# Sixteen instead of 32 expert columns left out of the dense expert matrix, in a one-core two-block kernel

**Profiler page.** How to read it: one execution, slowest core, us unless ns; L and a number is a source line. 1 busy time by engine, 2 the same in 40 slices (tenths; PEclk the granted TensorE clock), 3 DMA queues, 4 the chain that set the end, 5 groups by cost and what they waited for, 6 DMA issues and landing times. The chain is left out here.

```text
span 3368.8 us, 37730 instructions
## 1 busy us (share of the span) xinstructions
PE 2976.6 (88%) x14064; PEld 2398.1 (71%) x14064; DVE 2600.1 (77%) x3915; ACT 1692.1 (50%) x2761; POOL 646.5 (19%) x565
## 2 busy tenths in 40 slices
PE   8999999999999999999999999986653543699998
PEld 7998998888888888888888888842211331566766
DVE  7786767775556878786557675799889887989997
ACT  6554556554445555554435763123434776644444
POOL 0000000000000000000000000555544334356663
PEclk9999999999999999999999999998876666589999
DMA  6554555555555555555556558999999999989997
GB/s 235 163 151 154 162 173 175 173 165 200 187 184 179 186 188 188 188 188 200 185 196 224 175 183 277 341 381 420 421 416 401 426 427 425 371 336 391 402 393 287
DMA packets 428952, 885.89 MB, mean 263 GB/s; under 512 B 19068, under 2 KB 249373, under 8 KB 395233
## 3 DMA queue, kind: packets, MB, share of 16 engines
q1 hardware_dynamic: 347208, 453.16, 40.3%
q0 software_dynamic: 80544, 429.95, 31.7%
q10 hardware_dynamic: 1016, 0.35, 0.0%
HBM read 881.30 MB, written 2.10 MB: 262 GB/s over the span
## 5 line engine op out<-in xcount | busy, mean ns | idle before, releaser
L2620 DVE TENSOR_TENSOR wl<-raw,wh 128x1024 fp32r<-128x1024 f32 (+1 forms) x720 | 850.9, 1187 | 563.0 <-ACT wh L2073 561.3
L2073 ACT ACTIVATE wh<-raw 128x1024 fp32r<-128x1024 f32 (+1 forms) x720 | 740.6, 1031 | 893.9 <-PE W L1777 573.1
L1767 PE MATMUL W<-u,wh 128*128 128x512 f32 x2040 | 722.6, 397 | 0.0
L1765 PE MATMUL W<-u,wl 128*128 128x256 f32 x2176 | 603.1, 282 | 0.2 <-DVE u L2582 0.2
L3061 DVE CUSTOM_DVE_ANT_0 Ub<-Ub,W 128x2048 f32<-128x2048 f32 x227 | 514.7, 2282 | 47.2 <-DMA Ub<-in_peer_u,ids 39.1
L1767 PEld LDWEIGHTS W<-u,wh 128*128 128x128 f32 x2040 | 383.3, 188 | 88.3
L1775 PE MATMUL W<-wh,u 128*128 128x512 f32 (+1 forms) x1152 | 436.2, 379 | 1.2 <-DVE u L2980 1.0
L1777 PE MATMUL W<-wh,u 128*128 128x512 f32 (+1 forms) x1152 | 427.9, 371 | 0.0
L1776 PE MATMUL W<-wl,u 128*128 128x512 f32 (+1 forms) x1152 | 427.6, 371 | 0.0
L1765 PEld LDWEIGHTS W<-u,wl 128*128 128x128 f32 x2176 | 410.8, 189 | 6.3 <-issue 0.5
L3197 POOL DMA_INDIRECT Ub<-in_peer_u,ids x256 | 263.9, 1031 | 413.2 <-DVE dots L3061 288.2
(11 more groups left out here) (401 smaller groups left out, 4840.5 us busy)
## 6 DMA issues: line engine op xcount, KB each, us to landing
raw<-in_w_in SPq DMA_DIRECT2D x128, 1024.0 KB, 5.2
raw<-in_w_up SPq DMA_DIRECT2D x88, 1024.0 KB, 4.8
Vr<-in_peer_v SPq DMA_DIRECT2D x128, 512.0 KB
raw<-in_w_down SPq DMA_DIRECT2D x44, 1024.0 KB, 5.0
raw<-in_w_in SPq DMA_DIRECT2D x144, 256.0 KB, 3.4
raw<-in_w_out SPq DMA_DIRECT2D x32, 1024.0 KB, 5.0
raw<-in_w_proj_a SPq DMA_DIRECT2D x16, 1024.0 KB, 5.0
Wb<-in_peer_w_q SPq DMA_DIRECT2D x16, 1024.0 KB, 6.7
```

The source lines that it names most:

```text
L1765: i = q.matmul(pr[h][:, 0:T], vl, xh, start=False, stop=False)
L1767: i = q.matmul(o, vh, u[:, :, kk, :], start=False, stop=last)
L2073: q.activation(wh[:, s % NS, 0:b.half], r, ACT.Copy).then_inc(s_hi, 1)
L2620: q.tensor_tensor(wl[:, s % NS, 0:b.half], r, wh[:, s % NS, 0:b.half].bitcast(F32), SUB).then_inc(s_lo, 1)
```

**Old kernel.**

| | before |
|---|---|
| time, median of 3 | 3372.71 us (3370.61 to 3372.91) |
| the profiled execution, its time / its span | 3370.61 us / 3368.8 us |
| PE / DVE / ACT / POOL busy | 88% / 77% / 50% / 19% |
| HBM read | 881.30 MB |
| mean granted clock of TensorE | 0.932 |

**Reference program.**

```python
def peer(x, w_q, sub_keys, expert_u, expert_v):
    ...                                   # scores, top 16 of each head: ids, g
    def block(args):                      # 128 tokens
        xt, it, gt = args
        u = jnp.take(expert_u, it, axis=0)
        act = jax.nn.gelu(jnp.einsum('td,tkd->tk', xt, u)) * gt
        v = jnp.take(expert_v, it, axis=0)
        return jnp.einsum('tk,tkd->td', act, v)
    ...
    return x + peer(...)                  # then the last rms_norm
```

**Modification.** LATE goes from 32 to 16. So 112 instead of 96 columns of tile 1 go into the built matrix, and 144 instead of 160 asides are left (128 for the upper half, 16 for the lower). The spikes of tile 1 wait for 16 more weighed columns; each of the last 16 dots is planned behind two spikes instead of one of the last 32 behind one each. The schedule of the `peer_u` buffers (U_SETS) and of tile 1's one-hots is moved along, and the index vector of the late columns is written at once and is half as long.

```diff
-LATE = 32
+LATE = 16
 BUILT = 128 - LATE
...
-U_SETS = ((48, (0, 1, 2, 3)), (190, (0, 1, 2, 3, 4, 5)), (218, (0, 2, 3, 4, 5)), (256, (2, 3, 4, 5)))
+U_SETS = ((48, (0, 1, 2, 3)), (206, (0, 1, 2, 3, 4, 5)), (236, (0, 2, 3, 4, 5)), (256, (2, 3, 4, 5)))
...
-            yield lambda: self.dotted.get(U_LAST[0]) if i >= 60 else self.dotted.get(U_LAST[1]) if i >= 56 else from_dot(184 + i - 32)
+            yield lambda: self.dotted.get(U_LAST[0]) if i >= 60 else self.dotted.get(U_LAST[1]) if i >= 56 else from_dot(196 + i - 32)
...
-            if dot is not None and n >= 128 + BUILT and self.spiked < n - 127 - BUILT:
+            if dot is not None and n >= 128 + BUILT and self.spiked < 2 * (n - 127 - BUILT):
...
-        fsum = at("fsum", [2, 5], cw_o + 1152)
+        fsum = at("fsum", [2, 5], cw_o + 1088)
...
-                if 128 * t + 16 * h >= 128 + BUILT:
-                    q.tensor_scalar(vlow[:, 16 * h - BUILT:16 * h - BUILT + 16], sel[:, :], 2.0, None, MUL).then_inc(s_vid, 1)
+                if (t, h) == (1, 7):
+                    q.tensor_scalar(vlow[:, :], sel[:, 16 - LATE:16], 2.0, None, MUL).then_inc(s_vid, 1)
...
-                e.wait_ge(s_vid, 16 + LATE // 16 if k >= BUILT else 8 + k // 16 + 1)
+                e.wait_ge(s_vid, 8 + k // 16 + 1 if upper_half else 17)
```

**After the run.** The kernel now needs 0.92% more time.

| | before | changed |
|---|---|---|
| time, median | 3372.81 us | 3403.94 us (3403.06 to 3404.88) |
| ratio to before | | 1.0092, interval 1.0076 to 1.0108 |
| the profiled execution, its time / its span | 3370.61 / 3368.8 us | 3398.21 / 3396.3 us |
| HBM read | 881.30 MB | 872.91 MB |
| mean granted clock of TensorE | 0.932 | 0.933 |

The change costs 31.1 us by the medians.

A forecast was written before the change was run, and what follows sets the result against it. The prediction took the last build to gate the dense products, and VectorE, DMA and TensorE to be all near full in the dense stage. It summed +29 - 5 - 17 = +7 us to 3380 us, range 3362 to 3393.

The forecast's parts named there:

- three terms: Whole kernel: later start of the builds +29 us, fewer waits in the builds -5, fewer asides in the dense stage -17.
- how long sixteen more columns take: Ahead of tile 1's builds: 16.8 MB more gathers, 39 us at 425 GB/s, and 37 us of VectorE; slip about 29 us.
- 10 us off: Just before the builds: some 10 us of the extra columns is covered, VectorE being idle 9.3 us while transfers ran on.
- The builds: right in kind, half the size: Tile 1's 32 group builds: doubling the spikes per dot gives little back, perhaps 5 us of waits vanish.
- The counter-case: In the builds: VectorE's dots set the pace, or TensorE's clock rises; 20 us and more less, about 3360 us; faster 0.24.
- the ring: In the builds: ScalarE, TensorE and ScalarE again with two buffers set the pace, 92 us for 32 groups, however many dots.
- The dense stage: right in kind, too large: Dense stage: 16 asides fewer free 20.5 us of VectorE, 20.8 of DMA; TensorE's idle some 20 us; 13 to 20 back, say 17.

**Why the prediction was wrong.**

The prediction was 3380 us, 7 us slower, with a range of 3362 to 3393 us, and slower as the likeliest outcome (0.54). The kernel became 31 us slower, 3403.94 us. The sum had three terms, and each has the right sign, but all three sizes were off, the first by far the most. In the two traces: the builds begin 45.0 us later (forecast 29), take 9.6 us less (forecast 5), and the dense stage takes 7.9 us less (forecast 17). That makes +27.5 us, the whole difference of the spans.

**The main cause.** The builds (the 32 groups in which tile 1's part of the expert matrix is made) wait for 240 instead of 224 weighed columns, and each column needs a gather of 1.05 MB ahead of its dot, on a DMA that is already full. The builds therefore begin 45.0 us later, at 2904.8 instead of 2859.8 us, and nothing behind them can start. With the late builds alone (the changed kernel with as many asides, the gathered columns that VectorE multiplies and adds during the dense stage, as before) the kernel took 3409.24 us, 37.6 us more than before. With half the bytes in the gathers of columns 208 to 239 and all else as changed, the builds began 22.6 us earlier and the kernel took 3383.92 us, 20.0 us less than the changed one.

**The step that failed most: how long sixteen more columns take.** The prediction charged 39 us for their 16.8 MB at 425 GB/s, and then took 10 us off, because VectorE was idle for 9.3 of 20 us just before the builds. The 16 dots took 49.3 us: column 223's had ended by 2854.4 us, column 239's by 2903.7 us, 3.1 us apart, where back-to-back dots in the kernel before are 2.2 us apart (2779.50, 2781.71, 2783.91 us). In the changed kernel DMA moved 426 GB/s at a busy share of 1.02 between 2840 and 2880 us, and VectorE was still idle for more than 5 of each 20 us; it waited for a gather before 11 dots between 2860 and 2905 us. The Trainium skill's page "DMA: Bandwidth & Descriptors", section "Where 436 GB/s comes from", puts the ceiling of the SBUF ports at 435 GB/s. The trace agrees: its 426 GB/s lie just under that.

**Why 10 us was too much to take off.** The 9.3 us were two kinds of waiting. About 4 us were waits for gathers, and idle time of an engine that waits for a full DMA can't be used by more work that needs the same DMA. The other 5 us were a wait for the builds' own start: before, the copy of the turned weights, with which the builds begin, came 5.2 us after the last dot that it needs, since TensorE was still at a row of tile 0; now it came 1.1 us after. So about 4 us did come back, by the shorter way from the last dot to the copy.

**What was left out of that step: other traffic in the same stretch.** Once tile 0's last row is multiplied, the first four loads of the dense stage (2.1 MB) go out. Before, that was at 2878.85 us, after the builds had begun; now it was at 2871.44 us, while the builds still waited for gathers. With these loads held until column 239 is dotted, the builds began 5.6 us earlier, and the median was 3393.64 us. The 2.1 MB at 425 GB/s are 5 us. Tile 0's last three rows of `peer_v` (0.52 MB each, nearly 4 us together), which before were multiplied among the first builds, landed in the stretch too; no run holds them back. With the two, 39 + 5 + 4 makes 48 of the 49.3 us, and less the 4 us of the shorter way, 44 of the 45.

**The builds: right in kind, half the size.** The prediction said that doubling the spikes per dot gives little back, because each group goes round ScalarE (spikes), TensorE (product) and ScalarE (copy) with two buffers, 14.4 us for five groups, or 92 us for 32. The builds took 91.9 us, but that the two agree is luck: five groups now took 13.7 us, which makes 87.5 us for 32, and the rest lies ahead of the first group and behind the last. They had taken 101.5 us before, so 9.6 us came back, not 5; the prediction's own 92 us, set against the 101.5 us in the trace before, would have given that. VectorE's busy time in the builds fell from 95.0 to 59.5 us, so it was not their limit afterwards. Most of the gain lies at their start: the first 12 of the 31 steps from one copy out of TensorE to the next took 38.0 us before and 30.6 us now, the other 19 took 55.3 and 52.9 us. Before, three rows of tile 0 (8.5 us of TensorE) were multiplied among those first steps, and now all were done ahead of the builds; how much of the gain is theirs was not tried. The counter-case, that the clock rises and halves the products, hardly happened: the mean granted clock over the builds was 0.58 before and 0.61 now, mostly the lower level (1.2 GHz) with some stretches at the upper one. A run that takes ScalarE out of the ring was not made, so that the ring is the limit is read from the timeline and was not tried.

**The dense stage: right in kind, too large.** It was forecast that TensorE, idle for about 5.5 us of 100, caps what 16 asides fewer can give, and 17 us were written down: most of that idle time. The asides alone, left out of the kernel before, gave 5.0 us (3366.60 against 3371.62 us). In the changed kernel VectorE's work fell by 20.6 us, but TensorE's wait for VectorE (for `Al`) only from 26.6 to 20.7 us, and VectorE's own wait for ScalarE's `Vh` grew by 13.8 us. It is not a hard floor: with 32 asides fewer the kernel before took 3353.91 us, 18.4 us less.

**The sum as it should have been:** 39 us of gathers and 9 us of other transfers ahead of the builds, less 4 us of the shorter way to the copy, about 10 us back in the builds, 6 to 8 us in the dense stage: +26 to +28 us by the trace.

**What to carry to other kernels.**

Moving work from a late stage to an early one is paid for at the early stage's limit, and by everything that waits behind it: here 8.4 MB less traffic in all, but 16.8 MB more ahead of a gate, with DMA half idle behind the gate (a share of 0.57 over the builds). Before crediting an engine's idle time, ask of each wait what ended it: here the 4 us of waits for the full DMA gave nothing, and the 5 us behind another engine's work gave 4 back. Then add what else will use the same resource in that stretch. Where three engines were all above 90% busy, taking work from one at first turned mostly into its waiting for another.

**What the runs showed of the hardware that was not expected.**

With half rows of `peer_u` DMA moved 291 GB/s at a share of 0.81 (2860 to 2880 us), about 359 GB/s at a full share, against 426 GB/s at 1.02, about 418, with whole rows. That is not a price of 4 KB rows as such: in the dense stage, where all rows have 4 KB, 404 GB/s at 1.02 and 378 at 0.99 make about 396 and 382. In the traces' records of DMA packets, between 2840 and 2860 us, a packet of 4 KB took 159 ns in the median with whole and with half rows of `peer_u`, and one of 8 KB 309 ns; with half rows the mean of the 4 KB packets was 186 ns, some taking several times as long. What held those up stays open.
